# Modulation rows through memory, broadcasts by DMA, scores over 64 rows

**Profile.** One profiled execution on the slowest core, in us unless ns is written; L12 is line 12 of the kernel. 1 busy time (PEld: TensorE's weight loads), 2 busy tenths in 40 slices (PEclk: granted clock), 3 DMA queues, 4 the chain that ended last, 5 costly groups with the idle time before them and its releaser, 6 DMA issues.

```text
span 1936.8 us, 27043 instructions
## 1 busy us (share of the span) xinstructions
PE 1672.5 (86%) x9982; PEld 985.4 (51%) x9983; DVE 689.6 (36%) x1676; ACT 322.4 (17%) x709; POOL 206.7 (11%) x324
## 2 busy tenths in 40 slices
PE   4999998989969999999795799799969979777773
PEld 2555445754556556665352444476446645444441
DVE  2093655661452212222122477564351111111112
ACT  3110115550210000000000301364110000000000
POOL 0000000000012212222111000000002211111111
PEclk9999998999969999999998799899969999999997
DMA  9347156001259999899998621100169999999994
GB/s 384 143 196 329 66 213 261 1 1 44 92 221 425 426 426 426 341 425 424 428 424 336 246 98 76 44 1 1 76 242 426 425 426 426 425 426 426 426 424 185
DMA packets 51369, 524.57 MB, mean 271 GB/s; under 512 B 10696, under 2 KB 11368, under 8 KB 21872
## 3 DMA queue, kind: packets, MB, share of 16 engines
q1 hardware_dynamic: 33968, 481.51, 59.3%
q0 software_dynamic: 14624, 31.80, 4.3%
q10 hardware_dynamic: 2720, 10.49, 1.4%
HBM read 515.08 MB, written 25.95 MB: 279 GB/s over the span
## 4 chain that ended last, share of the span: by engine, by line
PE 61%; DMA 29%; DVE 7%; ACT 2%; issue 1%; POOL 0%; ACTq 0%; POOLq 0%; DVEq 0%
DMA ring<-in_e_down_dram 25%; PE ps L757 22%; PE ps L534 9%; PE ps L563 7%; PE ps L703 6%; PE ps L598 3%; PE ps L629 2%; PE ps L613 2%; PE ps L484 2%; PE ps L601 2%; DMA xres<-in_ctx_tokens_dram 1%; DMA r<-y_dram 1%; PE ps L745 1%; PE ps L493 1%; PE ps L682 1%
## 5 line engine op out<-in xcount | busy, mean ns | idle before, releaser
L757 PE MATMUL ps<-ring,r 128*64 128x256 f32 (+1 forms) x3920 | 534.2, 427 | 80.4 <-DMA ring<-in_e_up_dram 33.7
L757 PEld LDWEIGHTS ps<-ring,r 128*64 128x64 f32 x3920 | 309.7, 138 | 290.0 <-issue 132.6
L757 PE MATMUL ps<-r 128*64 128x256 f32 (+1 forms) x1760 | 238.2, 423 | 31.7 <-DMA r<-in_e_up_dram 14.1
L1349 DVE TENSOR_TENSOR r<-r,ps 128x128 f32<-128x128 f32 x142 | 34.5, 284 | 540.2 <-PE ps L757 540.2
L757 PEld LDWEIGHTS ps<-r 128*64 128x64 f32 x1760 | 141.1, 137 | 121.0 <-issue 54.5
L534 PE MATMUL ps<-r,ring 128*128 128x512 f32 (+1 forms) x480 | 179.3, 534 | 3.2 <-ACT r L1472 1.6
L563 PE MATMUL ps<-ring,r 128*128 128x512 f32 (+1 forms) x384 | 155.9, 560 | 0.0
L703 PE MATMUL ps<-ring,r 128*128 128x512 f32 x320 | 140.2, 594 | 2.2 <-ACT r L1622 2.2
L534 PEld LDWEIGHTS ps<-r,ring 128*128 128x128 f32 x480 | 92.0, 194 | 93.7 <-issue 87.5
L1369 DVE TENSOR_TENSOR r<-ps,r 128x512 f32<-128x512 f32 x71 | 49.1, 692 | 215.7 <-PE ps L757 215.7
L1645 ACT ACTIVATE r<-ps 128x256 f32<-128x256 f32 x71 | 27.2, 383 | 559.2 <-PE ps L757 559.2
(11 more groups left out here) (192 smaller groups left out, 1480.9 us busy)
## 6 DMA issues: line engine op xcount, KB each, us to landing
ring<-in_e_gate_dram SPq DMA_DIRECT2D x44, 2048.0 KB, 33.1
ring<-in_e_up_dram SPq DMA_DIRECT2D x44, 2048.0 KB, 35.1
ring<-in_e_down_dram SPq DMA_DIRECT2D x44, 2048.0 KB, 35.5
ring<-in_w_mod_dram SPq DMA_DIRECT2D x24, 2048.0 KB, 17.5
r<-in_e_gate_dram SPq DMA_DIRECT2D x20, 2048.0 KB, 35.9
r<-in_e_up_dram SPq DMA_DIRECT2D x20, 2048.0 KB, 38.1
r<-in_e_down_dram SPq DMA_DIRECT2D x20, 2048.0 KB, 38.4
ring<-in_w_in_dram SPq DMA_DIRECT2D x8, 2048.0 KB, 20.4
```

The source lines that it names most:

```text
L757: mm = pe.matmul(ps[g * B:(g + 1) * B, bank, 0:width], x, w[:, k, g * width:(g + 1) * width], start=(k == first), stop=(k == last), tile_p ...
```

**Timings so far.**

| what | value |
|---|---|
| median of three runs | 1939.59 us (1939.04 to 1943.37) |
| the profiled execution, its own time | 1938.68 us |
| its span | 1936.8 us |
| TensorE busy | 1672.5 us (86%) |
| VectorE busy | 689.6 us (36%) |
| ScalarE busy | 322.4 us (17%) |
| GpSimd busy | 206.7 us (11%) |
| chain that ended last | PE 61%, DMA 29%, DVE 7%, ACT 2%, issue 1% |
| expert matmuls (L757), two groups of the page | 534.2 us and 238.2 us busy, weight loads apart |
| DMA busy share, slices 13 to 21 of 40 | nine tenths or more, eight tenths in one; 424 to 428 GB/s, 341 in one |
| moved by DMA | 524.57 MB |
| mean granted TensorE clock | 0.955 |

**Task.**

```python
def reference(...):
    for l in range(DEPTH):                       # DEPTH = 2
        last = l == DEPTH - 1
        mod = jax.nn.silu(c) @ mod_w[l] + mod_b[l]
        mod_c = jax.nn.silu(c_ctx) @ mod_w[l] + mod_b[l]
        sh1, sc1, g1, sh2, sc2, g2 = jnp.split(mod[:, None, :], 6, axis=-1)
        csh1, csc1, cg1, csh2, csc2, cg2 = jnp.split(mod_c, 6, axis=-1)
        hx = rms_norm(x, norm1_g[l]) * (1 + sc1) + sh1
        hc = rms_norm(ctx, norm1_g[l]) * (1 + csc1) + csh1
...
        ya, yb = conv_mixers(...)                # yb: a layer norm over 256 channels, then silu
        o_g = global_attn(q_g, k_g, heads(xv_g), kc_g, vc_g)
        o_w = window_attn(q_w, k_w, heads(xv_w), kc_w, vc_w, sink_d[l])
        x = x + g1 * (jnp.concatenate([ya, yb, o_g, o_w], axis=-1) @ w_out[l])
...
        hx2 = rms_norm(x, norm2_g[l]) * (1 + sc2) + sh2
        x = x + g2 * hier_moe(hx2, *moe_p)       # 32 experts, 2 for each token
...                                              # layer 0: the same for ctx
    return x
```

**Modification.** Only the first four modulation chunks of each layer (shift and scale of norm 1) are still turned on TensorE. GpSimd's queue stores the other sixteen from `mod_row` to memory, reads them back with the four groups side by side over 128 partitions, VectorE adds the groups, the bias and the amplitude within attention, and the vectors are stored again. SyncE's queue then reads them back over all partitions in place of the spreading transposes and copies. Scores are taken over 64 rows of the unpadded keys. The root of the layer norm's variance is taken on one column for each tile of tokens and spread by transposes into PSUM. The first scores and their maxima come ahead of the last unit's rotation. In layer 1 two query-key-value units are projected ahead of the convolution projections, beside the arriving tokens.

```diff
     conv = [("conv", ct) for ct in CONV_ORDER]
     qkv = [("qkv", u) for u in range(QKV_UNITS)]
     if layer:
-        return conv + qkv
+        return qkv[:QKV_AHEAD] + conv + qkv[QKV_AHEAD:]
...
+MOD_TURNED = [m * 12 + n for m in range(DEPTH) for n in range(4)]
+MOD_ROWS = [m * 12 + n for m in range(DEPTH) for n in range(4, 12)]
...
+        mod_part = [nc.dram_tensor(f"mod_part{l}", (4, 2, 4 * D), F32, kind="Internal").ap() for l in range(DEPTH)]
+        mod_vec = [nc.dram_tensor(f"mod_vec{l}", (2, 4 * D), F32, kind="Internal").ap() for l in range(DEPTH)]
...
+            def broadcasts(layer, first, end, signal):
+
+                done = bc_ready[signal][layer]
+                for b in range(first, end):
+                    n, dst, j = bc_list(layer)[b]
+                    src = mod_vec[layer][j:j + 1, n * D:(n + 1) * D]
+                    if dst is g2_rows:
+                        sp.dma_start(dst[0:HD, j, :], src[:, 0:512].partition_broadcast(HD)).then_inc(done, 16)
+                        sp.dma_start(dst[HD:P, j, :], src[:, 512:D].partition_broadcast(HD)).then_inc(done, 16)
+                    else:
+                        sp.dma_start(dst[:, j, :], src.partition_broadcast(P)).then_inc(done, 16)
...
+                    if n == 3:
+                        sp.wait_ge(qkv_psum, QKV_UNITS * (layer + 1))
+                        sp.wait_ge(mod_vec_ready, 16 * (layer + 1))
+                        broadcasts(layer, 0, bc_before(layer, "sh2"), "g1")
+                        sp.wait_ge(o_psum[layer], len(units_of(layer)) // 2)
+                        broadcasts(layer, bc_before(layer, "sh2"), bc_before(layer, "g2"), "norm2")
+                    if n == SLOTS:
+                        sp.wait_ge(x_mid[layer], 2 * tiles)
+                        broadcasts(layer, bc_before(layer, "g2"), len(bc_list(layer)), "g2")
...
+                if layer and u < QKV_AHEAD:
+                    pe.wait_ge(h1_act, h1_count(layer, False) + u + 1)
+                    pe.wait_ge(h1_vec, h1_count(layer, True) + u + 1)
...
             def ln_sums(layer, which):
 
                 if which == 0:
                     pe.wait_ge(conv_done[layer], 2 * len(streams_of(layer)))
-                    src = catT[:, 2:4, :]
                 else:
                     pe.wait_ge(ln_sq, 2 * layer + 2)
-                    src = square
+                    for t in range(tiles_of(layer)):
+                        for i in range(2):
+                            mm = pe.matmul(ps[:, 2, t:t + 1], square[:, i, t * P:(t + 1) * P], ones[:, 0:1],
+                                           start=(i == 0), stop=(i == 1))
+                    mm.then_inc(ln_psum, 1)
+                    return
                 for j, t0, tn in streams_of(layer):
                     for i in range(2):
-                        mm = pe.matmul(ps[:, 2 + j, 0:tn], ones, src[:, i, t0:t0 + tn], start=(i == 0), stop=(i == 1))
+                        mm = pe.matmul(ps[:, 2 + j, 0:tn], ones, catT[:, 2 + i, t0:t0 + tn], start=(i == 0), stop=(i == 1))
+                mm.then_inc(ln_psum, 1)
...
+            def ln_spread(layer):
+
+                pe.wait_ge(ln_rstds[layer], 1)
+                for t in range(tiles_of(layer)):
+                    mm = pe.transpose(ps_flat[:, 1024 + t * P:1024 + (t + 1) * P],
+                                      ln_rstd[:, t:t + 1].to_broadcast([P, P]), ident)
                 mm.then_inc(ln_psum, 1)
...
             def scores(layer, u, unit):
                 i, group, kv, r = unit
                 a, b = key_tiles(layer, group, i)
                 w = (b - a) * P
-                q = qT[:, group * 2 + r, i * P:(i + 1) * P]
-                bank = (u % 2) * 2
+                rows = slice(kv * HD, (kv + 1) * HD)
+                q = qT[rows, group * 2 + r, i * P:(i + 1) * P]
+                bank = score_bank(u)
                 if u >= 2:
                     pe.wait_ge(exp_done[layer], u - 1)
-                if u == 0 or u == 4:
-                    pe.wait_ge(keys_padded[layer], 2 * (group + 1))
+                if u == 4:
+                    pe.wait_ge(qkT_ready, QKV_UNITS * layer + QKV_UNITS)
                 if w:
                     masks = []
                     if group == 1 and i > 0:
                         masks.append((512 - w, cst("mask_prev")))
                     if group == 1 and i < XT - 1:
                         masks.append((512 - P, cst("mask_next")))
-                    pe.matmul(ps[:, bank, 512 - w:512], q, kT_pad[:, group, kv, a * P:b * P], start=True, stop=not masks)
+                    pe.matmul(ps[:, bank, 512 - w:512], q, kT[rows, group, a * P:b * P], start=True, stop=not masks,
+                              tile_position=(kv * HD, 0))
                     for m, (at, mask) in enumerate(masks):
                         pe.matmul(ps[:, bank, at:at + P], ident, mask, start=False, stop=m == len(masks) - 1)
-                pe.matmul(ps[:, bank + 1, 0:C], q, kT_pad[:, group, kv, S:TOK], start=True, stop=True).then_inc(s_psum[layer], 1)
+                pe.matmul(ps[:, bank + 1, 0:C], q, kT[rows, group, S:TOK], start=True, stop=True,
+                          tile_position=(kv * HD, 0)).then_inc(s_psum[layer], 1)
...
                 pe.wait_ge(qkT_ready, QKV_UNITS * layer + NT)
-                pe.wait_ge(ln_stds[layer], 1)
+                pe.wait_ge(ln_centred, 3 * layer + 3)
                 scores(layer, 0, units[0])
+                if layer == 0:
+                    pe.wait_ge(mod_ready, 3)
+                    pe.wait_ge(mod_rows, 12 * DEPTH)
                 scores(layer, 1, units[1])
                 qk_transposes(layer, QKV_UNITS - 1)
-                pe.wait_ge(qkT_ready, QKV_UNITS * layer + QKV_UNITS)
...
-            def broadcast(layer, b):
-
-                _, column, _, j = bc_list(layer)[b]
-                if column is None:
-                    pe.wait_ge(amp_ready[layer], 4)
-                if b >= 2:
-                    pe.wait_ge(bc_ready[layer], b - 1)
-                for k in range(KD):
-                    value = amp[:, j, k:k + 1] if column is None else mod[:, layer, column + k, j:j + 1]
-                    mm = pe.transpose(ps_flat[:, bc_bank(b) * 512 + k * P:bc_bank(b) * 512 + (k + 1) * P],
-                                      value.to_broadcast([P, P]), ident)
-                mm.then_inc(bc_psum[layer], 1)
...
-                for b in range(sent):
-                    broadcast(layer, b)
...
-                    if sent < nb:
-                        broadcast(layer, sent)
-                        sent += 1
-                        if sent == nb:
-                            pe.wait_ge(bc_ready[layer], nb)
...
+                        if layer and n == CONV_ORDER[0]:
+                            h1_transposes(layer, 2 * QKV_AHEAD, NT)
                         conv_projection(layer, n)
+                        if layer and CONV_AT[n] < QKV_AHEAD:
+                            qk_transposes(layer, CONV_AT[n])
                     if kind == "qkv":
+                        if layer and n < QKV_AHEAD:
+                            h1_transposes(layer, 2 * n, 2 * n + 2)
                         qkv_projection(layer, n)
                         if n in (LN_MEAN, LN_VAR):
                             ln_sums(layer, 0 if n == LN_MEAN else 1)
-                    if turned is not None:
+                        if n == LN_VAR + 1:
+                            ln_spread(layer)
+                    if turned in MOD_TURNED:
...
+            def mod_sum(layer):
+
+                ve.wait_ge(mod_loaded, 16 * (layer + 1))
+                for n in (128, 64):
+                    own(nc.vector.tensor_tensor(mod_in[:, 0:n], mod_in[:, 0:n], mod_in[:, n:2 * n], ALU.add))
+                    settle()
+                both = mod_in[:, 0:64].rearrange("p (j e) -> p j e", j=2)
+                own(nc.vector.tensor_tensor(both, both, sml(layer, "mod_b_rows").unsqueeze(1).to_broadcast([P, 2, 32]), ALU.add))
+                settle()
+                scales = both[64:96, :, :]
+                nc.vector.scalar_tensor_tensor(out=scales, in0=scales, scalar=1.0,
+                                               in1=sml(layer, "norm2")[64:96, :].unsqueeze(1).to_broadcast([32, 2, 32]),
+                                               op0=ALU.add, op1=ALU.mult).then_inc(mod_summed, 1)
...
+            def ln_root(layer):
+                t = tiles_of(layer)
+                ve.wait_ge(ln_stds[layer], 1)
+                nc.vector.reciprocal(ln_rstd[:, 0:t], ln_rstd[:, 0:t]).then_inc(ln_rstds[layer], 1)
+
             def ln_scale(layer):
-                n = S + (C if layer == 0 else 0)
-                ve.wait_ge(ln_stds[layer], 1)
-                own(nc.vector.reciprocal(ln_std[:, 0:n], ln_std[:, 0:n]))
-                settle()
+                n = tiles_of(layer) * P
+                ve.wait_ge(ln_psum, 3 * layer + 3)
                 for i in range(2):
```

(157 more changed lines are left out.)

16 lines of the change are left out of this document (6 added, 10 removed).

**Predicted.** Experts keep DMA engines busy 90% or more while TensorE waits on weights; between them the chain is mostly TensorE. Savings 12.6 + 10 + 8 + 10 + 12 = 52.6 us, with 3 us left as allowance, gave 1890 us, range 1880 to 1904.

**Outcome.** Run time stayed within half a per cent, down by 0.45%.

The kernel after takes 1932.36 us (median of 6 runs, 1930.02 to 1934.44) against 1940.65 us for the kernel before (6 runs). The ratio is 0.9955, 95% interval 0.9943 to 0.9967: 8.3 us less, where 50.6 us less than the 1940.65 us was forecast.

What follows compares the result with a forecast made beforehand.

Steps and rivals of the forecast that it cites:

- small sums: In attention: with later broadcast data and shifted waits on weights, 3 us left in the forecast as an allowance.
- Turns off TensorE: Layer 0's modulation rows: 16 of 24 turns leave TensorE, each holding it 0.79 us on the chain: 12.6 us saved.
- The way to slower that was feared: Modulation rows: each of 16 GpSimd stores holds ScalarE's next copy and TensorE 4 us; 1951 us; chance of slower 0.02.
- The gap ahead of the first scores: Layer 0, last projection to first scores: TensorE nearly idle 16.1 us; smaller reciprocal, no key padding, earlier scores save 10 us.
- Two units ahead in layer 1: Layer 1: two query-key-value units, 13.73 us, run while residual tiles are still coming; 12 us saved.
- the smaller reciprocal of the layer norm: Layer 1, ahead of the first scores: the reciprocal takes 3.27 us; 8 us saved.
- Broadcasts: Between output projections, 0.87 us each, six in layer 0 and three in layer 1: with their waits about 10 us saved.

**Why the prediction missed.**

The forecast was 1890 us; the kernel took 1932.36 us against 1940.65 us, faster but far outside the range of 1880 to 1904 us.

**Scores over 64 rows: the step that failed.** The forecast listed turns, the gap ahead of attention, broadcasts and two early projections, and gave the new form of the scores no price: attention was taken to keep its length but for small sums. It grew from 119.8 to 139.7 us in layer 0 and from 95.6 to 111.6 us in layer 1, 36.0 us in all. This is the main cause: the form alone, put into the kernel before, made it 37.9 us slower (1978.85 us against 1940.95), and the changed kernel with padded keys over 128 rows took 1904.94 us. TensorE alternates between scores over 64 rows and transposes, masks and values over 128. At full clock a change into scores or into masks adds 0.19 to 0.20 us in the chain, one into the transposes 0.14 us, and one into the values nothing. Beside this the trace shows that the next weights no longer load while the last product runs: the masks' weights began to load 0.48 us ahead of the scores' end before (368.61 against 369.09 us), and 0.07 us ahead after (365.51 against 365.58). A pair of masked units, with eight changes, grew from 6.08 to 7.39 us; with the masks moved behind both 64-row products, which leaves four changes, it took 6.85 us.

**Half clock at the start of attention: a part of the same step.** In the kernel before, TensorE comes to attention out of a wait, and the windows of 6 us from 308 us on had a granted clock of 0.53, 0.76 and 0.96; with only the scores changed to 64 rows they had 0.50, 0.50 and 0.50, and then 0.75. In the changed kernel the first scores still run at full clock, right behind a projection, but after the waits for the first maxima the clock is 0.50 from 297 to 309 us and 0.51 to 315. With the scores taken over 128 rows of the unpadded keys, in the same order of work, it was 0.87 and 0.84 from 297 to 309 us. The marks of the first scores and of the second pair's values are, in the kernel before:

```profile
308.55 2.04 PE ps L598 x2
...
328.27 1.46 PE ps L629 x24
```

and in the kernel after:

```profile
291.71 1.05 PE ps L652 x2
...
319.08 1.46 PE ps L685 x24
```

Layer 0 so needed 27.4 us (from 291.64, where the first record of the scores starts) where it had needed 19.7 us; with 128 rows of unpadded keys it was 19.8 us again. So 7.7 us of layer 0's 19.9 arose there, and the same count in layer 1 gives 4.9 of 16.0 us. The other 23.3 us arose at a granted clock of 1.00 and go with the changes of rows. For layer 0's 7.7 us the steps of the chain allow an estimate: changes of rows took about 2.5 us of it (0.19 us for the first unit, three times 0.29 at half clock, as a product of 512 columns behind transposes took 2.00 us over 64 rows and 1.71 over 128, 0.15 into transposes and 1.27 in the masked pair), which leaves about 5 us to the longer half clock. No run separates the two.

**Turns off TensorE: right.** The forecast took 0.79 us for each of the sixteen turns of a modulation row. Fourteen of them lay ahead of the eleventh projection of queries, keys and values in layer 0. It began at 273.39 us instead of 285.37, 12.0 us sooner; 14 times 0.79 us is 11.1. The other 1.0 us was there already at the end of the first convolution projection and has nothing to do with turns: it ran 10.56 us instead of 13.57, and the granted clock of the first 60 us was 1.00 instead of 0.91. The way to slower that was feared, each store landing too late for ScalarE's next copy of a row, didn't happen: the stores landed in 1.7 us (median, 7.1 at most), and ScalarE's copies waited for nothing but TensorE's sums.

**The gap ahead of the first scores: right in kind, read off a wrong mark.** The forecast took 10 us of a gap of 16.1 us in layer 0. The last projection was taken to end at 292.44 us, because the chain of waits leaves TensorE there for VectorE's reciprocal. The timeline of the kernel before has one more:

```profile
295.33 7.13 PE L563 MATMUL ps<-ring,r 128*128 128x512 f32 x16
...
308.55 2.04 PE L598 MATMUL ps<-r 128*128 128x512 f32 x2 [2.78 <-ACT r L1597]
```

It ends at 302.5 us, so the gap was 6.1 and not 16.1 us. Of it 5.8 us went. From the start to the first scores 16.9 us were saved, of the 22.6 forecast for turns and gap.

**Two units ahead in layer 1: right in kind.** The forecast took 12 us for two projections moved ahead of the convolutions, and 8 us for the smaller reciprocal of the layer norm. The two projections run from 1068 to 1084 us, while the residual tiles are still coming, and up to the first scores the two together saved 17.6 us of 20. Part is lost again: the two units after the convolutions wait 0.5 and 2.1 us for VectorE's rotations.

**Broadcasts: right.** The loads that replace the spreading transposes were to save 10 us. From the end of attention to the first gather 5.5 and 3.5 us were saved, 9.0 together. The output projection waited only for VectorE's last values (0.71 us), not for the loads.

Without attention the stretches came to 44.6 us less, against a forecast of 49.6 (1890 us against the 1939.59 us measured ahead of it). The arithmetic on removed work held to about a tenth, and 36.0 of the 42 us between forecast and result are the one term left out.

**What to carry to other kernels.**

Count how often TensorE changes the number of rows that it works over, not only its products: here most changes cost 0.19 to 0.20 us, and with the longer half clock that went with them two attention stages of 80 units took 36 us more. The zero padding that was spared is cheaper: with it back in the changed kernel the time was 27.4 us less. Where small products are wanted between large ones, put those of one form side by side, which gave back 8.4 us here at no cost. And before a gap is read off a chain of waits, look at the engine's own timeline: the chain may have left the engine while it still worked.

**What the runs showed of the hardware that was not expected.**

- Most changes between products over 64 and over 128 rows added 0.19 to 0.20 us to the chain at full clock (0.14 us into transposes, nothing into values); a 64-row product behind another of the same rows added nothing (0.43 us for 256 columns in both forms).
- In the kernel before and its copy with only the scores changed, after the same wait and beside the same DMA traffic, TensorE's granted clock was still 0.50 from 320 to 326 us with scores over 64 rows, and 0.96 with scores over 128 rows. The runs show that the form of the scores makes this difference; they don't show by what.
- The sixteen stores of modulation rows, each two transfers through GpSimd's queue, landed in 1.7 us (median, 7.1 at most) and cost TensorE nothing on the chain.
